# Attention by pairs of heads: sums over values in alternating column halves, sparse scores in alternating row halves

## The diff under test

In the first block and in the sparse attention the sums over values are taken by pairs of heads: one bank, head 2j in columns 0 to 63 of the array and head 2j+1 in columns 64 to 127, their matmuls alternating, and one copy out of 128 partitions. The pair stands where the odd head's sums stood. In the sparse attention, the scores of two heads are one TensorE step, before the even head's softmax, the matmuls alternating between rows 0 to 63 and 64 to 127; the softmax steps keep their places. In the first block the turned probabilities go to two buffers of their own, in memory that the latents held. Memory attention is left as it was.

```diff
-    def attention(nh, q, kk, scale, v, dst, dv, rdy, nks=(256, 256), pen=None):
+    def attention(nh, q, kk, scale, v, dst, dv, rdy, nks=(256, 256), pen=None, own=None):
 
         kept, turned, done = {}, {}, []
+        paired = dv == 64
+
+        def scores_of(h):
+            st = Step("scores" if pen is None else "scores_pen")
+            st.q, st.kk, st.nks, st.scale, st.rdy, st.pen = q(h), kk(h), nks, scale, rdy, pen
+            st.bk, st.sc, st.st, st.su = a_bank(), Scr.take(), Stat.take(), Stat.take()
...
+        second = []
         for h in range(nh + 2):
             if h < nh:
...
                 if pen is None:
...
+                    steps.append(scores_of(h))
+                elif h % 2 == 0:
+                    first = step("scores_two")
+                    first.heads = [scores_of(h), scores_of(h + 1)]
+                    steps.append(first.heads[0])
+                    second.append(first.heads[1])
                 else:
...
+                    steps.append(second.pop())
                 yield
             if h >= 2:
...
+                elif h % 2:
+                    g = h - 3
+                    st = step("att_outs")
+                    st.turns = [turned.pop(g), turned.pop(g + 1)]
+                    st.nks, st.bk, st.v, st.dst, st.g = nks, a_bank(), v, dst(g // 2), g
+                    for tu in st.turns:
+                        tu.sc.out = st.bk.full
+                    done.append(emptied(st.bk))
                 yield
             if 1 <= h <= nh:
                 g = h - 1
                 s = kept.pop(g)
                 st = step("att_turn")
-                st.s, st.nks, st.bk, st.sc = s, nks, a_bank(), Scr.take()
+                st.s, st.nks, st.bk, st.sc = s, nks, a_bank(), (own or Scr).take()
...
+        Turned = Ring([row(C[:, 2 * i:2 * i + 2, :]) for i in range(2)])
...
+        def scores_two(st):
+            for s in st.heads:
+                E.wait_ge(s.rdy)
+                E.wait_ge(s.bk.free)
+            for b in range(2):
+                for s in st.heads:
+                    r = mm(pair(s.bk.ps[:, :])[:, b, 0:s.nks[b]], s.q[:, b * 128:(b + 1) * 128], s.kk[:, 0:s.nks[b]])
+                    if b:
+                        r.then_inc(s.bk.full[0])
...
+        def att_outs(st):
+            for tu in st.turns:
+                E.wait_ge(tu.bk.out)
+            E.wait_ge(st.bk.free)
+            ps = [st.bk.ps[64 * u:64 * u + 64, :] for u in range(2)]
+            p3 = [pair(tu.sc.v) for tu in st.turns]
+            parts = [(0, 0, 256), (1, 0, 256)] if st.nks[0] == 256 else [(0, 0, 128), (0, 128, 256), (1, 128, 256)]
+            for i, (kt, q0, q1) in enumerate(parts):
+                for u in range(2):
+                    r = mm(ps[u][:, q0:q1], st.v(st.g + u, kt), p3[u][:, kt, q0:q1], kt == 0, i + 1 == len(parts) or q1 == 128)
             r.then_inc(st.bk.full[0])
...
+        def att_outs(st):
+            E.wait_ge(st.bk.full)
+            e.tensor_copy(st.dst, st.bk.ps[:, 0:S]).then_inc(st.bk.out[0])
```

More of the change, by code:

```diff
@@ L739, in take_up @@
         return f
-    def attention(nh, q, kk, scale, v, dst, dv, rdy, nks=(256, 256), pen=None):
+    def attention(nh, q, kk, scale, v, dst, dv, rdy, nks=(256, 256), pen=None, own=None):
         kept, turned, done = {}, {}, []
+        paired = dv == 64
[3 more added lines that the diff above has]
+            st.bk, st.sc, st.st, st.su = a_bank(), Scr.take(), Stat.take(), Stat.take()
+            st.p3 = pair(st.sc.v)
+            if pen is None:
+                st.max = P.next("att_max")
+                st.exp = emptied(st.bk)
+            else:
+                emptied(st.bk)
+                st.max = P.next("att_max")
+                st.exp = P.next("att_exp")
+            st.p = P.next("att_p")
+            st.st.out, st.su.out = st.exp, st.p
+            kept[h] = st
+            return st
+        second = []
@@ L744, in attention @@
         for h in range(nh + 2):
             if h < nh:
[L746 to L749, removed]
                 if pen is None:
-                    st.max = P.next("att_max")
-                    st.exp = emptied(st.bk)
-                else:
-                    emptied(st.bk)
-                    st.max = P.next("att_max")
-                    st.exp = P.next("att_exp")
@@ L757, in attention @@
-                st.p = P.next("att_p")
-                st.st.out, st.su.out = st.exp, st.p
-                kept[h] = st
+                    steps.append(scores_of(h))
[4 more added lines that the diff above has]
+                    second.append(first.heads[1])
+                else:
+                    steps.append(second.pop())
                 yield
@@ L761, in attention @@
             if h >= 2:
[L762 to L767, removed]
+                if not paired:
+                    g = h - 2
+                    tu = turned.pop(g)
+                    st = step("att_out")
+                    st.turn, st.nks, st.bk, st.v, st.dst, st.dv, st.g = tu, nks, a_bank(), v, dst(g), dv, g
+                    tu.sc.out = st.bk.full
[6 more added lines that the diff above has]
+                    for tu in st.turns:
+                        tu.sc.out = st.bk.full
+                    done.append(emptied(st.bk))
@@ L951, in main @@
                                             lambda h, kt: V[:, kt, h * 64:(h + 1) * 64],
-                                            lambda h: O[(h % 2) * 64:(h % 2) * 64 + 64, h // 2, :], 64, [qd, kd, vd]), W1A)
+                                            lambda j: O[:, j, :], 64, [qd, kd, vd], own=Turned), W1A)
             late["od"] = od
@@ L1592, in sparse @@
                                          lambda h: DA[64 * (h % 2):64 * (h % 2) + 64, 4, :], 0.125,
-                                         lambda h, kt: V2[:, kt, :], lambda h: O[64 * (h % 2):64 * (h % 2) + 64, h // 2, :], 64,
+                                         lambda h, kt: V2[:, kt, :], lambda j: O[:, j, :], 64,
                                          [rp, pen, dd], nks=nks, pen=lambda b: PEN[:, 128 * b:128 * b + nks[b]])
@@ L2176, in att_out @@
             E.wait_ge(st.bk.free)
[L2177 to L2184, removed]
+            p3, dv = pair(st.turn.sc.v), st.dv
+            for kt in range(2):
+                r = mm(st.bk.ps[0:dv, 0:S], st.v(st.g, kt), p3[:, kt, :], kt == 0, kt == 1)
+            r.then_inc(st.bk.full[0])
+        def att_outs(st):
[8 more added lines that the diff above has]
+                    r = mm(ps[u][:, q0:q1], st.v(st.g + u, kt), p3[u][:, kt, q0:q1], kt == 0, i + 1 == len(parts) or q1 == 128)
             r.then_inc(st.bk.full[0])
@@ L2494, in pe_program @@
                      tile_down=tile_down, scatter=scatter, wide=wide, copy_rs=gemm_step, up_gate=gemm_step, shift_rs=gemm_step, y_out=gemm_step, sums=sums_step, spread=spread, hsums=hsums, kk_norm=hspread, y_norm=hspread, gain_norm=hspread, kr_rope=kr_rope, q=gemm_step, q_turn=q_turn,
-                     values1=values1, values2=rows_of_weights, values3=rows_of_weights, conv_mean=conv_mean, scores=scores, scores_pen=scores, att_turn=att_turn,
-                     att_out=att_out, gm_mix=gm_mix, decay=decay, v_low=v_low, v_mix=v_mix, rw_bonus=rw_bonus, g_turn=g_turn, g_product=g_product, g_low=g_low, g_w=g_w,
+                     values1=values1, values2=rows_of_weights, values3=rows_of_weights, conv_mean=conv_mean, scores=scores, scores_two=scores_two, att_turn=att_turn,
+                     att_out=att_out, att_outs=att_outs, gm_mix=gm_mix, decay=decay, v_low=v_low, v_mix=v_mix, rw_bonus=rw_bonus, g_turn=g_turn, g_product=g_product, g_low=g_low, g_w=g_w,
                      g_double=g_double, g_merge_z=g_merge_z, g_merge=g_merge, g_solve=g_solve, g_out=g_out, g_state=g_state, state=state, y_state=y_state, y_center=y_center,
@@ L3636, in dve_program @@
                      mem_key=mem_key, mem_rs=mem_tokens, fold=fold, mean=mean, hrs=hrs, scaled=scaled, res_scale=res_scale, residual=residual, kr_rope=kr_rope, glu=glu, conv=conv,
-                     conv_mean=conv_mean, conv_z=conv_z, conv_y=conv_y, q_turn=q_turn, scores=scores, scores_pen=scores_pen, att_out=att_out, times=times,
+                     conv_mean=conv_mean, conv_z=conv_z, conv_y=conv_y, q_turn=q_turn, scores=scores, scores_pen=scores_pen, att_out=att_out, att_outs=att_outs, times=times,
                      short=short, gelu=gelu, gm_gelu=gelu, gelu_end=gelu_end, gm_stats=gm_stats, gm_root=gm_root, gm_norm=gm_norm, gm_mix=gm_mix, half_bias=half_bias, merge=merge, add_x=add_x_step, add_x_w=add_x_step,
```

## The computation

```python
# first block: 8 heads, keys of 64 + 32, values of 64
s = (jnp.einsum('bqhd,bkhd->bhqk', qn, k_nope)
     + jnp.einsum('bqhr,bkr->bhqk', qr, k_rope))
p = jax.nn.softmax(s.astype(jnp.float32) * scale, axis=-1).astype(v.dtype)
return jnp.einsum('bhqk,bkhd->bqhd', p, v)
...
# second block: 8 heads of 64 share one key and one value; query block i sees what an index selects
_, sel = lax.top_k(score, top_k)
valid = sel < limit[None, :, None]
ks, vs = gather(k, sel), gather(v, sel)
s = jnp.einsum('bqhd,bqkd->bqhk', qb, ks).astype(jnp.float32) * (DSA_HEAD_DIM ** -0.5)
p = jax.nn.softmax(jnp.where(valid[:, :, None, :], s, NEG_INF), axis=-1)
return jnp.einsum('bqhk,bqkd->bqhd', p.astype(vs.dtype), vs)
```

## Where the time went without the edit

| | |
|---|---|
| time, median of 3 runs (lowest to highest) | 2664.26 us (2662.75 to 2671.51) |
| the profiled execution: span | 2661.5 us |
| TensorE matmuls busy | 2508.8 us, 94% |
| TensorE weight loads busy | 2330.5 us, 88% |
| VectorE busy | 1927.7 us, 72% |
| ScalarE busy | 1289.2 us, 48% |
| GpSimd busy | 383.1 us, 14% |

### Profiler output for the unedited kernel

One profiled execution on the slowest core, in us unless ns is written; L12 is line 12 of the kernel. 1 busy time (PEld: TensorE's weight loads), 2 busy tenths in 40 slices (PEclk: granted clock), 3 DMA queues, 4 the chain that ended last, 5 costly groups with the idle time before them and its releaser, 6 DMA issues. The chain is left out here.

```text
span 2661.5 us, 51334 instructions
## 1 busy us (share of the span) xinstructions
PE 2508.8 (94%) x20616; PEld 2330.5 (88%) x20616; DVE 1927.7 (72%) x3119; ACT 1289.2 (48%) x1955; POOL 383.1 (14%) x315
## 2 busy tenths in 40 slices
PE   8989999999898999989989899989988999999998
PEld 8888899998888999988888899979887888888886
DVE  6898777568987676777675676768565658577787
ACT  5454354444543554443344444443334447465675
POOL 0000000000000000000000000000000437457686
PEclk9999999999999999999999999999999999999999
DMA  6444445555544455431133455432142558567697
GB/s 223 165 162 141 143 152 187 185 176 165 174 135 138 157 189 176 152 127 66 50 127 127 134 186 188 157 100 74 41 150 84 190 180 275 186 216 252 222 325 258
DMA packets 136043, 434.90 MB, mean 163 GB/s; under 512 B 15456, under 2 KB 26080, under 8 KB 135680
## 3 DMA queue, kind: packets, MB, share of 16 engines
q1 hardware_dynamic: 95488, 288.35, 32.3%
q0 software_dynamic: 36368, 139.48, 15.4%
q10 hardware_dynamic: 3952, 3.79, 0.5%
HBM read 430.51 MB, written 1.05 MB: 162 GB/s over the span
## 5 line engine op out<-in xcount | busy, mean ns | idle before, releaser
L2876 DVE TENSOR_TENSOR wl<-wf,wh 128x1024 fp32r<-128x1024 f32 (+2 forms) x620 | 728.2, 1204 | 185.6 <-ACT wh L2516 184.2
L2035 PE MATMUL ps<-b,wh 128*128 128x256 f32 x2832 | 806.6, 285 | 56.0 <-DVE wl L2876 21.3
L2037 PE MATMUL ps<-b,wl 128*128 128x256 f32 x2832 | 798.3, 282 | 0.0
L2036 PE MATMUL ps<-b,wh 128*128 128x256 f32 x2832 | 797.7, 282 | 0.0
L2516 ACT ACTIVATE wh<-wf 128x1024 fp32r<-128x1024 f32 (+2 forms) x620 | 624.9, 1038 | 224.7 <-PE ps L2037 185.7
L2035 PEld LDWEIGHTS ps<-b,wh 128*128 128x128 f32 x2832 | 539.9, 191 | 68.4 <-issue 47.2
L2036 PEld LDWEIGHTS ps<-b,wh 128*128 128x128 f32 x2832 | 539.9, 191 | 0.1
L2037 PEld LDWEIGHTS ps<-b,wl 128*128 128x128 f32 x2832 | 539.5, 191 | 0.0
L2035 PE MATMUL ps<-HH,wh 128*128 128x256 f32 x1264 | 374.8, 297 | 19.4 <-DVE wl L2876 19.1
L2036 PE MATMUL ps<-HL,wh 128*128 128x256 f32 x1264 | 361.7, 286 | 0.0
L2037 PE MATMUL ps<-HH,wl 128*128 128x256 f32 x1264 | 361.2, 286 | 0.0
(11 more groups left out here) (241 smaller groups left out, 3581.4 us busy)
## 6 DMA issues: line engine op xcount, KB each, us to landing
wf<-in_w_in_b SPq DMA_DIRECT2D x112, 512.0 KB, 4.3
wf<-in_w_in SPq DMA_DIRECT2D x80, 512.0 KB, 3.7
wf<-in_w_ffn_g SPq DMA_DIRECT2D x44, 512.0 KB, 3.3
wf<-in_w_ffn_u SPq DMA_DIRECT2D x44, 512.0 KB, 4.4
wf<-in_w_out SPq DMA_DIRECT2D x32, 512.0 KB, 3.3
wf<-in_w_ffn_out SPq DMA_DIRECT2D x32, 448.0 KB, 4.2
wf<-in_ffn_wg SPq DMA_DIRECT2D x22, 512.0 KB, 3.3
wf<-in_ffn_wu SPq DMA_DIRECT2D x22, 512.0 KB, 4.3
```

The costliest lines, as they stand in the source:

```text
L2035: e.matmul(o, stat[0], mov[0], start=first, stop=False)
L2036: e.matmul(o, stat[0], mov[1], start=False, stop=False)
L2037: return e.matmul(o, stat[1], mov[0], start=False, stop=end)
L2876: e.tensor_tensor(u.wlo, u.buf, u.whi.bitcast(F32), SUB).then_inc(u.lo[0])
```

## On the chip

Faster: a run takes 0.55% less time than it did.

The changed kernel takes 2657.93 us (median of 6 runs, 2650.02 to 2664.55), against 2671.9 us (2662.75 to 2675.13) for the kernel before, timed beside it: a ratio of 0.9945, 95% interval 0.9929 to 0.9961, so it is faster by 0.55% or 14.7 us. The profiled execution of after has a span of 2651.6 us, 9.9 us less than that of before, at a mean granted clock of TensorE of 0.975 (share of its full speed) against 0.978.

What follows compares the result with a forecast made beforehand. TensorE was taken to bound both stretches; about 7.5 us from sparse sums, 9.5 from the first block's and 5 from scores made about 22 us, two thirds arriving: 14 us, thus 2650 us, range 2640 to 2663.

Steps and rivals of the forecast that it cites:

- About 22 us less on TensorE, by the ratio of an operation that alternates halves already: Both attentions: sums at 158 ns priced by the spread of head norms, 78 ns; with scores, about 22 us off TensorE.
- The three terms: TensorE: sparse sums 15.2 to about 7.5 us, first block's sums 18.8 to about 9.5, sparse scores 5 us less.
- The term for the scores: Sparse attention: scores are half or more of 27.0 us shared with the index's scores; 5 us taken off.
- Alternation as the means: Both attentions: two heads go into the array's two halves, priced by head norms that already alternate column halves.
- Two thirds arrive: Whole kernel: of about 22 us off TensorE, 14 us reach the end, giving 2650 us.
- TensorE bounds both stretches: TensorE busy 159.00 of 170 us around the first block's attention and 59.79 of 60 us in the sparse attention.
- the wait before the sums over values: First block: a pair's sums wait for the second head's turned copy, a wait costing 6.6 us even now.
- Paired scores hold shared banks, and others wait: Sparse scores, turned copies: recurrence waits, 1.5 us in 16 pairs, 24 us, 2674 us; slower by over 0.3%: chance 0.13.
- The 16 fewer copies are not added, since VectorE isn't the bound: VectorE loses 16 of 32 copies of 414 ns, 6.7 us, not added to the gain; it helps weight splits.

Runs made afterwards that it cites:

- the sums alone: The change with sparse scores taken head by head again, so only the sums are paired, against the kernel before: 2659.59 us, ratio 0.9959.
- the pairs in line: The change with a pair's matmuls of one half issued first, then the other's, against the kernel before: 2655.63 us, ratio 0.9943.

## Review

### Why the prediction was right

The kernel was forecast at 2650 us, 14 us less than the 2664 measured by then, by two thirds of 22 us taken off TensorE; it became 0.55% or 14.7 us faster (2657.93 us, against 2671.9 for the kernel before beside it). **The main cause is that the two halves of TensorE's array work at the same time.** With the pairs kept but both heads of each in the same half, the eight matmuls of a pair of sums took 1.94 us instead of 1.08, and the kernel took 1.0007 times the time before; with the halves, and the same number of copies, 0.9958. That is 12.3 us between two kernels that differ in little else, at like mean clocks (0.972 and 0.971).

- *"About 22 us less on TensorE, by the ratio of an operation that alternates halves already": right in sum, partly by luck.* The three terms (sums of the first block, sums and scores of the sparse attention) shrank by 22.3 us on TensorE. Sparse sums went from 15.2 to 7.7 us, forecast 7.5. The term for the scores was mis-sized: 5 us, measured 7.2, as a pair's scores take 0.93 us where one head's took 0.92. The first block's sums were to fall to 9.5 us and fell to 11.2. There the clock decided, not the price: five of the eight pairs took 1.08 us, as long as one head before, and three, which met the lower clock level, 1.81 to 1.97. The two errors nearly cancel.
- *Alternation as the means: hardly needed here.* With all matmuls of one half issued before those of the other, the kernel was as fast within the noise (0.9943), and a pair of the first block took 1.09 us against 1.08. The sparse sums did lose by it: 10.0 us instead of 7.7 in all, and the sparse stretches were 1.4 and 0.8 us longer. A reader of the diff takes the alternating loops for its core; what counts for most of the gain is that two halves are given work in one step.
- *"Two thirds arrive": right in size, with help from a term left out.* 14.7 of 22.3 us is two thirds. But with two copies per pair, as many as before, the ratio was 0.9958, that is 11.2 us or half; if the difference is real, the copies, which the forecast put at nothing, made up the rest of the two thirds, and that much was luck. Pairs in the first block alone give a ratio of 0.9982, all sums 0.9959, and the whole change 0.9945, with overlapping intervals. In stretches of the traces, cut at the same weight products and at equal clocks, the first block brings 3.0 and 2.9 us, sparse sums 3.3 and paired sparse scores 1.1 to 1.5 us in the layer where that could be read. If the other sparse layer is like it, that makes 5.9 + 2 x 4.8 = 15.5 us at most, close to the 14.7.
- *"TensorE bounds both stretches", by 59.79 busy of 60 us in the sparse attention: too good.* The 60 us end before the stretch does. Over the whole first sparse stretch, to its last weight product, TensorE was busy for 72.74 of 78.91 us in the kernel before, so 6.2 us were idle there already. In the first block the wait before the sums over values, 6.6 us before, stayed (6.9 us after).
- *"Paired scores hold shared banks, and others wait": the feared loss is real, but small.* Of 3.9 us that the paired scores took off TensorE in one sparse layer, 2.4 came back as waiting. 1.48 of it is the first pair's sums, which wait until VectorE has emptied the bank of the next pair's second scores. Forecast for this case were 24 us over the kernel, 1.5 us in each of 16 pairs; scores are paired in only 8 of them. What waits is the attention itself, not the recurrence.
- *"The 16 fewer copies are not added, since VectorE isn't the bound": the weakest step.* With two copies per pair the first block's first stretch took 108.38 us instead of 106.98, at the same clock, because TensorE waits longer for VectorE: for the convolution 2.8 instead of 2.1 us, for the weight splits 1.6 instead of 1.0. An engine that is busy for 87 of 107 us can still end a wait. For the whole kernel this share (0.9958 against 0.9945, intervals overlapping) is not settled.

On the overlap, the Trainium skill, page "TensorEngine Tiling (Array Packing)", section "Theoretical Speedup", gives a speedup of up to twofold for a dimension of at most 64. The runs here stay under that: 1.94 / 1.08 = 1.8 for sums of 256 columns and 1.57 / 0.93 = 1.7 for the scores.

### What to carry to other kernels

If a kernel already has an operation of the same tile shape that uses both halves, its time per instruction is a price for one that doesn't; here it forecast the sparse sums to 0.2 us. When two units of work are paired so that the array's halves overlap, look at what the pair holds longer (banks, buffers), as part of the gain was lost there. And where the clock's level differs between two executions, cut both traces at the same instructions and compare stretches with the same granted clock: the first block's first stretch took 106.98, 106.97 and 106.93 us, at 0.97 each, in the change, with the halves one after the other and with the sums alone, while whole runs of one kernel differed by 15.

### What the runs showed of the hardware

TensorE overlapped matmuls of the two column halves that the program gave one half after the other. In the trace with the pairs in line, the eight matmuls of a pair started two by two, 13 ns apart, and each two 215 to 267 ns after the two before, much as in the alternating order (7 ns apart). In one half they took 1.94 us, and none started less than 215 ns after the one before. The trace doesn't name the half, but two matmuls that start 13 ns apart can by this only be of different halves. So the second head's first matmul ran beside the first head's first, although three others stand between them in the program. With six matmuls per head the overlap was partial: 1.11 us for a pair of sparse sums in line, 0.88 alternating, 1.50 in one half.

The Trainium skill, page "TensorE: Matmul & The Clock Gate", section "Part 3: Packing small matmuls — row/col tiling", states that matmuls start and end in strict program order, without reordering. The measurement with the pairs in line speaks against that for the starts of matmuls in different column halves, and the measurement decides here; whether the ends leave the order too was not looked at.

The time differs with the granted clock by more than this change's parts bring. Six executions of the changed kernel lay between 2650.02 us at a mean of 0.975 and 2664.55 us at 0.970. Within the kernel, the first sparse stretch took 78.91 us in the kernel before, at 1.00, and 82.45 us at 0.93 with the first block's pairs alone, which leaves the code of that stretch as it was.
